# A hybrid decoder layer on eight cores: which weight slabs are kept as bf16 copies, and when rows and states are loaded

## The chip, the cores and the metric

The program runs on the 8 cores of one Trainium2 chip. Each core computes one prompt of 2048 tokens and 16 of the 128 sample tokens; every core reads all weights, and no core waits for another. The metric is the device time of the slowest core in microseconds (us). Differences of under 0.3% (6 us) count as none here, the spread of repeated runs of this kernel.

## The reference, cut to what matters

One decoder layer with three token mixers that read the same normalized row, and a feed-forward block behind them:

```python
xn = rmsnorm(x)
sc_b, sc_c, sc_x, z, xbc, dt, q, gates = split(xn @ w_in)
y_a = (sc_b * conv3(sc_c * sc_x)) @ w_sc_out                 # branch A
y_b = group_rmsnorm((ssd(silu(conv4(xbc)), dt) + d * xs) * silu(z)) @ w_ssm_out   # branch B
y_c = attention(q, mem_k, mem_v) @ w_attn_o                  # branch C
x = x + (sig(gA) * y_a + sig(gB) * y_b + sig(gC) * y_c) @ w_merge_o
x = x + (silu(rmsnorm(x) @ w_gate) * (rmsnorm(x) @ w_up)) @ w_down
y = rmsnorm(x)
```

The prompt goes through the SSD branch in chunks of 128, the sample tokens with one step of the recurrence on their own states (128 x 2048 numbers for each sample token, read and written back).

## The kernel before, in words

**Tiles and stages.** The prompt is cut into NT = 4 tiles of 512 tokens. A tile goes through the same stages each time: `xb` (SSD input, 6 slabs of weights), a long scan stage in which the `z` (4 slabs), `q` (2) and `A` (8) projections and then the `OA` stage (8 slabs: gates and output projections of branches A and C) fill the gaps of the chunked scan, then `OB` (8 slabs: gate and output projection of branch B), `mg` (the merge, 2 slabs `m`), `fg`/`fu` (feed-forward gate and up, 11 slabs `gu`) and `dn` (down, 6 slabs `d`). The sample tokens ride along: their keys and values are loaded in the scan stages of tiles 1 and 2, and their SSD states are updated in the feed-forward stages of tiles 1 and 2 (8 states each, with the last ones reaching into the next tile's `xb`), through three buffers of 1024 KB.

**The order.** `ORDER` is one list of steps written out by hand (`tile_order`). Each engine's program walks the whole list and does its own part of each step, so the list sets the order on every engine's queue. Steps that matter here: `("ldx", t, ..)` loads rows of x for the residual into `X` (SyncE, SP), `("s_w", t, ..)` the first states and the vectors that go with them (GpSimd, POOL, and SP), `("mg", t, 0, 0)` at which SP loads the next tile's rows into `Xn`, and `("fg", t, fb)` with fb from 0 to 21.

**Slabs.** All weights are f32 in HBM (`wpk`), laid out in 55 slabs per tile of 768 to 1024 KB in bf16. Three buffers `WR` of 1024 KB take them in turn. There are two ways to load one: `cast_load` on the POOL queue (L1974) reads f32 from `wpk` and converts on the way, two bytes read for each byte landed; `load_slab` on the SP queue (L2129) reads a bf16 copy from the scratch tensor `wsc`. `STORE_AT` says in which tile the copy of a slab is made: in that tile, right after the cast has landed, `store_slab` on SP (L2121) writes the buffer to `wsc`; later tiles use `load_slab`, tiles up to it `cast_load`. NT there means never: the slab is cast in all four tiles. A load of slab i is issued when TensorE (PE) starts slab i - 2, and it waits for `SLAB_DONE[i - 3]`, the last matmul on the same buffer, and, if slab i - 3 was stored, for the end of that store (`stored`). So a slab is asked for about two slabs of matmuls ahead of its use.

**Before**, the odd-numbered slabs of the tile are stored in tile 0, the even ones up to `OA` in tile 1, the even ones from `OB` on never. So tile 0 stores 27 slabs, tile 1 casts 28 and stores 14, and tiles 2 and 3 cast 14 each.

Of the kernel before, what the change touches and what calls it, by code (L numbers as in the profile page):

```python
# [15 lines left out]
NT = SEQ // T  # L16
# [49 lines left out]
TILE_SLABS = [k for k in PLAN if k[0] not in ("mk", "mv", "dt")]  # L66
# [9 lines left out]
LOAD_NO = {k: i for i, k in enumerate(LOADS)}  # L76

NCAST = len(MEM_SLABS) + len(TILE_SLABS)
STORE_AT = {k: 0 if n % 2 else 1 if k[0] in ("xb", "z", "q", "A", "OA") else NT for n, k in enumerate(TILE_SLABS)}


def from_f32(i):
# [156 lines left out]
def tile_order(t):  # L239
    o = [("dt", t)]  # L240
    for c in range(24):
        o.append(("xb", t, c))
        if t == 0 and c == 2:
            o += norm_turn("smix", 0, (0,))
        if t == 0 and c == 6:
            o += norm_turn("mem", 0, range(2))
        if t == 0 and c % 4 == 3:
            o.append(("s_xb", c // 4))
            if c in (7, 11):
                o += [("mk", c // 4 - 1, mc) for mc in range(2)] + [("mkT", c // 4 - 1, b) for b in range(4)]  # L250
            elif c in (15, 19):
                o += [("mv", c // 4 - 3, mc) for mc in range(2)]
        if t == 0 and 4 <= c < 9:
            o.append(("s_dt", c - 3))
        if t >= 2:
            o += state_units(t - 2).get(24 + c, [])
        if t in (1, 2) and c == 14:
            o.append(("s_kv", t))
        if t == NT - 1 and c == 2:
            o.append(("s_zl",))  # L260
        if c == 1:
            o.append(("dt2", t))
        if c == 3:
            o.append(("acs", t))
        if c == 5:
            o.append(("acs2", t))
            if t == 0:
                o += norm_rows("mem", 0, range(2))
        if c == 6:
            o.append(("acs3", t))  # L270
        if 3 <= c < 23:
            o.append(("xT", t, c - 3))
        if c >= 2 and c % 2 == 0:
            o += [("cv", t, c - 2), ("cv", t, c - 1)]
        if t and c < 9:
            o += final_norm(t - 1)[:7][c:c + 1]
        if t and c in (10, 12):
            o += final_norm(t - 1)[7 + (c == 12):8 + (c == 12)]
    o += [("cv", t, 22), ("cv", t, 23)]
    o += [s if s[0] in ("s_z", "s_zs", "s_yn", "s_cv", "s_cs", "s_tok", "s_sv") else (s[0], t) + s[1:] for s in scan_order(t)]  # L280
    o.append(("ldx", t, 0))
    if t == NT - 1:
        o.append(("pout",))
    for blk in range(8):
        o += [("gate", t, blk, 2), ("proj", t, blk, 2)]
        if t == NT - 1:
            o.append(("s_ob", blk))
        if t == 1 and blk in (2, 5):
            o.append(("s_p", {2: 1, 5: 2}[blk]))
        if t in (1, 2) and blk == 1:  # L290
            o.append(("s_w", t, 0))
    o.append(("ldx", t, 1))
    if t in (1, 2):
        o.append(("s_w", t, 1))
    if t == NT - 1:
        o.append(("s_mT",))
    for j in range(4):
        o.append(("mg", t, 0, j))
        if j:
            o.append(("nxm", "ffn", t, j - 1))  # L300
        if j >= 2:
            o += norm_turn("ffn", t, (j - 2,))
        o += [("mg", t, 1, j), ("nsq", "ffn", t, j), ("nvr", "ffn", t, j)]
        if j == 0 and t == NT - 1:
            o.append(("s_m",))
    o.append(("nxm", "ffn", t, 3))
    for fb in range(3):
        o += [("fga", t, fb), ("fua", t, fb)]
        if fb < 2:
            o += norm_turn("ffn", t, (fb + 2,))  # L310
    if t == NT - 1:
        o += norm_rows("sffn", 0, (0,))
    for fb in range(22):
        o += [("fg", t, fb), ("fu", t, fb)]
        if t == NT - 1 and fb == 0:
            o += norm_turn("sffn", 0, (0,))
        if t in (1, 2) and fb == 0:
            o.append(("s_dec", 8 * (t - 1)))
        if t == NT - 1 and fb % 2:
            o.append(("s_gu", fb // 2))  # L320
        if t in (1, 2) and fb >= 2:
            for i in (range(5) if fb == 2 else (fb + 2,)):
                o += state_units(t - 1).get(i, [])
        if t + 1 < NT and 9 <= fb < 21:
            o += norm_rows("mix", t + 1, range(4))[fb - 9:fb - 8]
    o.append(("dn", t, 0))
    if t + 1 < NT:
        o += norm_turn("mix", t + 1, range(4))
    o.append(("dn", t, 1))
    if t + 1 == NT:  # L330
        o += final_norm(t)
    return o
# [80 lines left out]
def st_slot(b):  # L413

    return b % 8 % 3
# [34 lines left out]
def build():  # L450
# [42 lines left out]
    def S(name):  # L493
        if name not in sems:
            sems[name] = E(nc.semaphore(name))
        return sems[name]
# [1464 lines left out]
    def pool_program(eng):  # L1961
# [22 lines left out]
        def load_state(b):  # L1984
            eng.dma_start(out=Stt[st_slot(b)], in_=st_T[b]).then_inc(S("st_ld%d" % st_slot(b)), 16)
# [9 lines left out]
        for step in ORDER:  # L1995
            kind = step[0]
# [43 lines left out]
            elif kind == "s_kv":  # L2040
                t = step[1]
                pool.wait_ge(S("fin"), 4 * t)
                for u in range(2):
                    load_kv(NSB * (t - 1) + u)
            elif kind in ("s_k", "s_v") and step[2] + 2 < NSB:
                u = NSB * (step[1] - 1) + step[2]
                pool.wait_ge(S("s_kv"), u)
                load_kv(u + 2)
            elif kind == "s_w" and step[2] == 0:
                t = step[1]  # L2050
                pool.wait_ge(S("pj_mm"), (t + 1) * 16)
                for i in range(3):
                    b = 8 * (t - 1) + i
                    if st_slot(b) < 2:
                        load_state(b)
            elif kind == "s_w":
                t = step[1]
                pool.wait_ge(S("mT"), (t + 1) * 8)
                for i in range(3):
                    b = 8 * (t - 1) + i  # L2060
                    if st_slot(b) == 2:
                        load_state(b)
            elif kind == "s_t":
                b = step[1]
                pool.wait_ge(S("s_st"), b * 4 + 4)
                eng.dma_start(out=sssmT[b], in_=Stt[st_slot(b)]).then_inc(S("so%d" % st_slot(b)), 16)
            elif kind == "s_ld":
                b = step[1]
                pool.wait_ge(S("s_tb"), b - 2)
                pool.wait_ge(S("so%d" % st_slot(b)), 16 * (st_turn(b) - 1))  # L2070
                load_state(b)
            elif kind == "s_dec":
                b = step[1]
                if b % 8 == 0:
                    pool.wait_ge(S("nxm"), NORM_NO[("ffn", b // 8 + 1, 3)] + 1)
                pool.wait_ge(S("hs_ld"), 112 + 48 * (b // 8))
                pool.wait_ge(S("st_ld%d" % st_slot(b)), 16 * st_turn(b))
                for g in range(4):
                    sv = Stt[st_slot(b)][:, g * 512:(g + 1) * 512].rearrange(h8, h=8)
                    eng.tensor_tensor(out=sv, in0=sv, in1=fap(decB[:, b, g * 8:g * 8 + 1], [[1, 8], [0, 64]]), op=ALU.mult).then_inc(S("s_sdec"), 1)  # L2080
            elif kind == "s_yn" and step[1] == 2:
                pool.wait_ge(S("s_dve"), V_DVE["gv"])
                pool.step(eng.tensor_scalar(out=gsv, in0=gsv, scalar1=1.0 / 512, scalar2=4 * EPS, op0=ALU.mult, op1=ALU.add))
                pool.after_step()
                eng.tensor_tensor(out=gsv, in0=gsv, in1=fap(mhalf[:, 0:1], [[0, 64]]), op=ALU.pow).then_inc(S("s_grs"), 1)
# [5 lines left out]
    def sp_program(eng):  # L2091
# [9 lines left out]
        def load_xn(t, j):  # L2101
            load(Xn[:, j, :], xin[t * T + j * 128:t * T + (j + 1) * 128, :], "xn_ld%d" % j)
# [42 lines left out]
        for step in ORDER:  # L2145
# [7 lines left out]
            if kind == "gate" and step[2:] == (1, 2):  # L2153
# [3 lines left out]
                sp.wait_ge(S("nxm"), max(NORM_NO[("mix", t, 3)], NORM_NO[("mem", 0, 1)]) + 1)  # L2157
                sp.wait_ge(S("BY_mm"), (t + 1) * 32)
                load_nrm(k)
            if kind == "mg" and step[2:] == (0, 0):  # L2160
                t = step[1]
                if t + 1 < NT:
                    sp.wait_ge(S("mT"), (t + 1) * 8)
                    for j in range(4):
                        load_xn(t + 1, j)
            elif kind == "fg" and step[2] == 0:
                next_nrm("ffn", step[1], "nxm", NORM_NO[("sffn", 0, 0) if step[1] == NT - 1 else ("ffn", step[1], 3)] + 1)
            elif kind == "dn" and step[2] == 0 and step[1] + 1 < NT:
# [33 lines left out]
                sp.wait_ge(S("fin"), 4)  # L2202
                load(ident1, cst[:, 0, :], "hs_ld")
            elif kind == "ldx":
                _, t, last = step
                if t == 0:
                    sp.wait_ge(S("s_sv"), 80)
                    sp.wait_ge(S("s_dve"), V_DVE["v"])
# [4 lines left out]
                else:  # L2213
                    sp.wait_ge(S("fin"), 12)
                    if last:
                        sp.wait_ge(S("s_dve"), V_DVE["mT"])
                for j in ((3,) if last else (0, 1, 2)):
                    load_x(t, j)
            elif kind == "s_w" and step[2] == 0:
                t = step[1]  # L2220
                sp.wait_ge(S("pj_mm"), (t + 1) * 16)
# [148 lines left out]
```

## Time and profile before

| what | value |
|---|---|
| median of 3 runs (lowest, highest) | 1990.96 us (1987.65, 1994.3) |
| the profiled execution | 2003.37 us; span of its slowest core, core 0: 2001.8 us |
| spans of the 8 cores | 1961.4 to 2001.8 us |
| TensorE busy | 1837.9 us, 92% of the span |
| DMA queue of POOL (casts, states, sample keys and values) | 161.30 MB, 45.4% of 16 engines |
| DMA queue of SP (copies, stores, rows) | 185.31 MB, 26.9% of 16 engines |

The profile is that of core 0. Its times run from the first instruction of the span; tile 0 takes 0 to 585 us of it (with the work on the memory tokens and the sample's first projections), tile 1 585 to 1052, tile 2 1052 to 1522, tile 3 the rest. In views of stretches a busy PE counts a matmul from start to its modelled end. "PEclk" is the granted TensorE clock as a share of 2.4 GHz, the mean of a stretch in which the clock stands at either of its two levels, 1.2 and 2.4 GHz. "DMA" is the mean busy share of the core's 16 DMA engines. MB are counted where they land, so a cast reads twice what it counts for.

### The profile page before, as it was taken

The page shows a single profiled execution, that of the slowest core. Times are in us where ns is not written, and L with a number is a line of the kernel's source. Part 1 is how long each engine was busy: PE and PEld are TensorE (multiplying, and loading weights), DVE is VectorE, ACT ScalarE, POOL GpSimd, SP SyncE. Part 2 cuts the span into 40 slices and gives each one's busy share as a digit, 9 for nine tenths or more (in the row PEclk, how much of TensorE's full clock was granted, in tenths as well). Part 3 has the DMA queues.
Part 4 walks back from the last instruction along what each step waited for, and adds up shares of the span by engine and source line. Part 5 has one row for each costly group of instructions (what it writes and reads, how often), then busy time and mean ns, then how long its engine had stood idle before and what let it go on. Part 6 is the DMA issues. An engine that isn't in the chain of part 4 may idle for free.

```text
span 2001.8 us, 37874 instructions; the slowest of 8 cores (1961.4 to 2001.8 us)
## 1 busy us (share of the span) xinstructions
PE 1837.9 (92%) x12642; PEld 917.6 (46%) x12642; DVE 977.6 (49%) x2205; ACT 901.5 (45%) x2050; POOL 428.8 (21%) x570
## 2 busy tenths in 40 slices
PE   4989989868889999988999999988999999999998
PEld 2544544333344554434444454434444445554553
DVE  4446786122125687523425488723434468743212
ACT  4446664022326666413517576512435667631211
POOL 0013432000000344202320144302321053310000
PEclk9899999989999999999999999999999999999999
DMA  9697779999997987988985555587985433365653
GB/s 214 118 178 153 138 143 167 196 191 182 184 210 185 228 201 168 215 219 191 263 233 181 147 152 143 148 206 194 240 234 183 159 101 110 106 170 138 159 121 101
DMA packets 63180, 349.03 MB, mean 174 GB/s; under 512 B 7136, under 2 KB 8800, under 8 KB 36864
## 3 DMA queue, kind: packets, MB, share of 16 engines
q0 software_dynamic: 27968, 161.30, 45.4%
q1 hardware_dynamic: 35024, 185.31, 26.9%
q8 instruction: 107, 1.75, 0.4%
q14 instruction: 81, 0.66, 0.1%
HBM read 405.21 MB, written 69.56 MB: 237 GB/s over the span
## 4 chain that ended last, share of the span: by engine, by line
PE 70%; DMA 15%; DVE 5%; issue 5%; ACT 4%; DVEq 0%; POOL 0%; ACTq 0%; SPq 0%; POOLq 0%
PE ps L761 35%; DMA WR<-wpk 9%; PE ps L1066 6%; PE ps L998 5%; PE ps L860 4%; PE ps L1015 3%; DMA wsc<-WR 3%; DMA WR<-wsc 2%; PE ps L840 2%; PE ps L766 2%; PE ps L885 1%; PE ps L887 1%; PE ps L1027 1%; PE ps L938 1%; PE ps L852 1%
## 5 line engine op out<-in xcount | busy, mean ns | idle before, releaser
L761 PE MATMUL ps<-G,WR 128*128 128x512 bf16 (+1 forms) x4160 | 936.2, 375 | 60.8 <-DMA WR<-wpk 49.5
L761 PEld LDWEIGHTS ps<-G,WR 128*128 128x128 bf16 x4160 | 394.9, 99 | 495.4 <-issue 116.5
L1974 POOL DMA_DIRECT2D WR<-wpk x115 | 63.5, 553 | 884.3 <-PE ps L766 253.5
L1559 DVE SCALAR_TENSOR_TENSOR sA<-sA,ps 128x512 f32<-128x512 f32 x96 | 65.9, 686 | 242.7 <-PE ps L1015 151.3
L1553 DVE TENSOR_TENSOR HB<-sA,ps 128x512 bf16<-128x512 f32 x88 | 60.3, 687 | 238.0 <-PE ps L761 168.8
L1351 ACT ACTIVATE Ltt<-ps,nbi 128x128 bf16<-128x128 f32 x512 | 146.5, 375 | 53.3 <-PE ps L887 52.7
L1066 PE MATMUL ps<-WR,HB 128*128 128x512 bf16 x704 | 157.4, 384 | 6.6 <-DMA WR<-wpk 6.6
L1460 ACT ACTIVATE sA<-ps 128x512 f32<-128x512 f32 x88 | 52.3, 597 | 174.6 <-PE ps L761 174.5
L998 PE MATMUL ps<-G,WR 128*128 128x512 bf16 x512 | 120.9, 379 | 5.1 <-DVE G L1797 4.6
L860 PE MATMUL ps<-WR,G 128*128 128x512 bf16 x512 | 120.3, 383 | 5.3 <-DVE HB L1559 3.2
L1015 PE MATMUL ps<-YN,WR 128*128 128x512 bf16 x512 | 117.9, 384 | 0.0
L1066 PEld LDWEIGHTS ps<-WR,HB 128*128 128x128 bf16 x704 | 68.6, 99 | 92.8 <-issue 14.8
L1226 ACT ACTIVATE G<-ps 128x512 bf16<-128x512 f32 (+2 forms) x73 | 51.7, 728 | 110.3 <-PE ps L788 80.5
L1553 DVE TENSOR_TENSOR X<-X,ps 128x512 f32<-128x512 f32 x32 | 21.9, 686 | 129.4 <-PE ps L1066 129.4
L1446 ACT ACTIVATE sA<-ps 128x512 f32<-128x512 f32 x64 | 38.2, 597 | 103.8 <-PE ps L761 83.3
L1453 ACT ACTIVATE sA<-ps 128x512 f32<-128x512 f32 x32 | 19.1, 597 | 139.5 <-PE ps L761 139.4
L2009 POOL TENSOR_TENSOR xddt<-HB,dsd 128x512 bf16<-128x512 bf16 x64 | 67.1, 1048 | 65.8 <-DVE Btok L1667 57.9
L2025 POOL TENSOR_TENSOR gst<-gst,eps 128x1 f32<-128x1 f32 x64 | 13.5, 211 | 312.7 <-ACT ynbt L1365 312.7
L1015 PEld LDWEIGHTS ps<-YN,WR 128*128 128x128 bf16 x512 | 50.9, 99 | 63.2 <-issue 4.9
L2019 POOL TENSOR_TENSOR Sf<-Sf,eac 128x512 f32<-128x512 f32 x64 | 69.5, 1087 | 37.0 <-ACT Sbf L1226 35.1
L1553 DVE TENSOR_TENSOR MCt<-Ltt,MCt 128x512 bf16<-128x512 bf16 x128 | 73.6, 575 | 7.6 <-ACT Ltt L1351 7.5
L998 PEld LDWEIGHTS ps<-G,WR 128*128 128x128 bf16 x512 | 48.6, 98 | 61.6 <-issue 7.1
(264 smaller groups left out, 2729.8 us busy)
## 6 DMA issues: line engine op xcount, KB each, us to landing
WR<-wpk POOLq DMA_DIRECT2D x73, 1024.0 KB, 11.7
WR<-wsc SPq DMA_DIRECT2D x71, 1024.0 KB, 6.3
wsc<-WR SPq DMA_DIRECT2D x27, 1024.0 KB, 11.5
WR<-wpk POOLq DMA_DIRECT2D x32, 768.0 KB, 10.1
WR<-wsc SPq DMA_DIRECT2D x32, 768.0 KB, 4.8
G<-st_ssmT POOLq DMA_DIRECT2D x12, 1024.0 KB, 13.0
sssmT<-G POOLq DMA_DIRECT2D x12, 1024.0 KB, 9.0
wsc<-WR SPq DMA_DIRECT2D x12, 768.0 KB, 8.1
```

The costliest lines, as they stand in the source:

```text
L761: ins = pe.eng.matmul(bank[:, t0:t0 + cn], w3[:, k, c0:c0 + 128], G1[:, k, t0:t0 + cn], start=k == 0, stop=k == 7)
L860: ins = pe.eng.matmul(bank[:, :], G1[:, k, j * 128:(j + 1) * 128], w3[:, k, :], start=k == 0, stop=k == 7)
L998: ins = pe.eng.matmul(bank[:, :], w3[:, k, :], src[:, k, :], start=k == 0, stop=k == 7)
L1015: ins = pe.eng.matmul(bank[:, :], w3[:, k, :], YN[:, k, :], start=k == 0, stop=k == 15)
L1066: ins = pe.eng.matmul(banks[j][:, :], hT_v[:, k0 + k, j * 128:(j + 1) * 128], w3[:, k, :], start=k0 + k == 0, stop=k0 + k == 21)
L1351: ins = act.eng.activation(out=Lt[n % 3][:, hh, :], in_=BANK[step][:, hh * 128:(hh + 1) * 128], func=AF.Exp, bias=nbi[:, h0 + hh:h0 + hh + 1])
L1460: act.eng.activation(out=sA[n % 2][:], in_=BANK[step][:, :], func=AF.Silu).then_inc(S("fg"), 1)
L1553: return dve.eng.tensor_tensor(out=out, in0=in0, in1=in1, op=op)
L1559: return dve.eng.scalar_tensor_tensor(out=out, in0=in0, scalar=scalar, in1=in1, op0=op0, op1=op1)
L1974: eng.dma_start(out=WR[i % NSLOT][:, 0:n], in_=src).then_inc(loaded(i)[0], 16)
L2009: eng.tensor_tensor(out=xdd[n % 2].rearrange(h8, h=8), in0=xs_v[:, j, g * 512:(g + 1) * 512].rearrange(h8, h=8), in1=fap(dsd4[:, j, g * 8: ...
L2019: eng.tensor_tensor(out=sv, in0=sv, in1=fap(eac4[:, 1, j, g * 8:g * 8 + 1], [[1, 8], [0, 64]]), op=ALU.mult).then_inc(S("Sdec"), 1)
```

## The change

`STORE_AT` is written anew: all `z`, `q` and `A` slabs are stored in tile 0. Of `OA`, `OB`, `m`, `gu` and `d`, those whose number n in the tile has n % 4 == 1 are: OA 1 and 5, OB 1 and 5, m 1, gu 3 and 7, d (0,0) and d (1,1). The other `OA` slabs are stored in tile 1, the rest never. `xb` is as before. Slabs whose way changes: z 0, z 2, q 0 and A 0, 2, 4, 6 (stored in tile 0 instead of tile 1), OA 3 and 7 (in tile 1 instead of tile 0), OB 3, OB 7, gu 1, gu 5, gu 9 and d (0,2) (never instead of in tile 0). Tile 0 now stores 26 slabs, tile 1 casts 29 and stores 9, tiles 2 and 3 cast 20 each.

The `X` rows are loaded one block of 128 rows (512 KB) at a time, at `OB` blocks 1, 3, 5 and after the last one, instead of three blocks ahead of `OB`. The next tile's `Xn` rows come one block at a time at `fg` steps 1, 4, 7 and 10 instead of four at the first merge step. The first three states of tiles 1 and 2 are loaded one each at `OB` blocks 1 and 4 and after `OB`, instead of two at block 1.

```diff
-STORE_AT = {k: 0 if n % 2 else 1 if k[0] in ("xb", "z", "q", "A", "OA") else NT for n, k in enumerate(TILE_SLABS)}
+STORE_AT = {k: 0 if k[0] in ("z", "q", "A") or n % 4 == 1 or k[0] == "xb" and n % 2 else 1 if k[0] in ("xb", "OA") else NT
+            for n, k in enumerate(TILE_SLABS)}
...
-    o.append(("ldx", t, 0))
     if t == NT - 1:
         o.append(("pout",))
     for blk in range(8):
...
-        if t in (1, 2) and blk == 1:
-            o.append(("s_w", t, 0))
-    o.append(("ldx", t, 1))
+        if t in (1, 2) and blk in (1, 4):
+            o.append(("s_w", t, {1: 0, 4: 2}[blk]))
+        if blk in (1, 3, 5):
+            o.append(("ldx", t, blk // 2))
+    o.append(("ldx", t, 3))
...
-            elif kind == "s_w" and step[2] == 0:
-                t = step[1]
-                pool.wait_ge(S("pj_mm"), (t + 1) * 16)
-                for i in range(3):
-                    b = 8 * (t - 1) + i
-                    if st_slot(b) < 2:
-                        load_state(b)
             elif kind == "s_w":
-                t = step[1]
-                pool.wait_ge(S("mT"), (t + 1) * 8)
...
+                t, part = step[1:]
+                if part == 1:
+                    pool.wait_ge(S("mT"), (t + 1) * 8)
+                else:
+                    pool.wait_ge(S("pj_mm"), (t + 1) * 16)
+                load_state(8 * (t - 1) + {0: 0, 2: 1, 1: 2}[part])
...
-            if kind == "mg" and step[2:] == (0, 0):
-                t = step[1]
-                if t + 1 < NT:
-                    sp.wait_ge(S("mT"), (t + 1) * 8)
-                    for j in range(4):
-                        load_xn(t + 1, j)
+            if kind == "fg" and step[1] + 1 < NT and step[2] in (1, 4, 7, 10):
+                sp.wait_ge(S("mT"), (step[1] + 1) * 8)
+                load_xn(step[1] + 1, step[2] // 3)
...
-                for j in ((3,) if last else (0, 1, 2)):
-                    load_x(t, j)
+                load_x(t, j)
```

## Rows read from the trace of the kernel before

**Rows 1.** The page: the chain that ended last, shares of the span.

```profile
PE 70%; DMA 15%; DVE 5%; issue 5%; ACT 4%; DVEq 0%; POOL 0%; ACTq 0%; SPq 0%; POOLq 0%
```

**Rows 2.** Stretches: PE, PEld, DVE, ACT, POOL busy; PEclk, DMA share, GB/s landed.

```profile
125.00:300.00 175.00, 160.78 (x1397) 87.13 (x1396) 129.96 (x271) 108.98 (x300) 61.53 (x82) 0.98 0.82 154
...
353.00:446.00 93.00, 67.45 (x313) 30.09 (x312) 22.11 (x29) 15.38 (x28) 5.80 (x11) 0.91 0.96 194
446.00:585.00 139.00, 119.54 (x575) 55.91 (x576) 25.91 (x35) 32.65 (x49) 7.91 (x15) 0.95 0.93 183
...
775.00:846.00 71.00, 67.86 (x477) 33.97 (x476) 45.23 (x75) 35.90 (x98) 22.93 (x33) 1.00 0.86 195
846.00:926.00 80.00, 66.24 (x333) 31.52 (x332) 24.28 (x35) 16.45 (x31) 12.86 (x17) 0.96 0.89 224
```

**Rows 3.** PE's waits for casts, 353 to 446, then 446 to 585: total, times, longest.

```profile
PE ps L1027 <- DMA WR<-wpk: 10.0, 2, 6.0
PE ps L761 <- DMA WR<-wpk: 9.8, 4, 4.6
...
PE ps L761 <- DMA WR<-wpk: 17.2, 7, 5.0
PE ps L1066 <- DMA WR<-wpk: 6.6, 4, 2.9
```

**Rows 4.** PE in order of time around the merge and gu 3 of tile 0.

```profile
420.02 9.52 PE L1027 MATMUL ps<-WR,HB 128*128 128x512 bf16 x32 [6.01 <-DMA WR<-wpk]
...
465.42 7.07 PE L761 MATMUL ps<-G,WR 128*128 128x512 bf16 x32 [0.50 <-DMA WR<-wpk]
```

**Rows 5.** The chain from 340 to 600, in time: the four stores in it.

```profile
359.48 15.71 DMA wsc<-WR
...
465.24 15.21 DMA wsc<-WR
...
501.42 15.25 DMA wsc<-WR
...
550.98 13.83 DMA wsc<-WR
```

**Rows 6.** DMA queues of 446 to 585: packets, MB, share of 16 engines.

```profile
q0 software_dynamic: 2276, 16.02, 74.3%
q1 hardware_dynamic: 1456, 9.31, 18.4%
```

**Rows 7.** PE's waits for slabs, 846 to 926, the two largest.

```profile
PE ps L761 <- DMA WR<-wpk: 8.9, 2, 5.4
PE ps L761 <- DMA WR<-wsc: 3.5, 2, 2.4
```

**Rows 8.** SP's DMA issues from 840 to 960: the loads of rows.

```profile
841.47 1.48 SPq L2095 DMA_DIRECT2D X<-x_prompt  x3
...
896.78 2.02 SPq L2095 DMA_DIRECT2D YN<-x_prompt  x4
```

**Rows 9.** DMA queues of 846 to 926.

```profile
q0 software_dynamic: 1296, 8.65, 53.7%
q1 hardware_dynamic: 2214, 9.21, 34.6%
```

**Rows 10.** DMA of 940 to 1010: queues, and casts with KB and us to landing.

```profile
q0 software_dynamic: 1902, 13.83, 80.8%
q1 hardware_dynamic: 583, 4.21, 18.5%
...
WR<-wpk POOLq DMA_DIRECT2D x4, 1024.0 KB, 11.9
```

**Rows 11.** Busy time of 940 to 1010, columns as in Rows 2.

```profile
940.00:1010.00 70.00, 70.00 (x379) 30.34 (x380) 28.81 (x45) 34.03 (x46) 27.59 (x33) 1.00 1.00 258
```

**Rows 12.** DMA of 1861 to 1941 (tile 3): POOL's queue, and the casts.

```profile
q0 software_dynamic: 746, 5.37, 36.1%
...
WR<-wpk POOLq DMA_DIRECT2D x4, 1024.0 KB, 8.1
```

More of the change, by code:

```diff
@@ L2048, in pool_program @@
                 load_kv(u + 2)
-            elif kind == "s_w" and step[2] == 0:
-                t = step[1]
-                pool.wait_ge(S("pj_mm"), (t + 1) * 16)
-                for i in range(3):
-                    b = 8 * (t - 1) + i
-                    if st_slot(b) < 2:
-                        load_state(b)
-            elif kind == "s_w":
-                t = step[1]
-                pool.wait_ge(S("mT"), (t + 1) * 8)
[L2059 to L2062, printed above, removed]
+            elif kind == "s_w":
+                t, part = step[1:]
[4 more added lines that the diff above has]
+                load_state(8 * (t - 1) + {0: 0, 2: 1, 1: 2}[part])
             elif kind == "s_t":
@@ L2204, in sp_program @@
             elif kind == "ldx":
-                _, t, last = step
+                _, t, j = step
+                last = j == 3
                 if t == 0:
```

## The prediction

> **What bounds the kernel now.** I read the chain that ended last first, then PE's waits, then one table of stretches to place them, and only then the DMA queues of the stretches that stood out. PE carries 70% of the chain and DMA 15% [rows 1]: this is a TensorE kernel that loses time to weights at certain places. The waits say where. In tile 0 PE waits for casts 10.0 + 9.8 us between 353 and 446 (`OB`, merge) and 17.2 + 6.6 us between 446 and 585 (feed-forward), 43.6 us in all [rows 3]; in those stretches the DMA engines are 0.96 and 0.93 busy [rows 2], so they are the bound and not the order of the loads. The granted clock there is 0.91 and 0.95: after a wait PE goes on at the lower of its two levels, 1.2 GHz, for a while (32 matmuls took 9.52 us behind a wait of 6.01 us, 7.07 us elsewhere [rows 4]). In tile 1 there are 12.4 us of such waits, from 846 to 926 [rows 7], and tile 2 repeats them at its `OB` and merge. Everywhere else PE waits for no slab worth a term. Between 940 and 1010, the feed-forward of tile 1, PE is busy for all 70 us, but the DMA engines are too: share 1.00 [rows 11]. That row is the risk in this change.
>
> **Prices.** Between 446 and 585 POOL's queue holds casts alone: 74.3% of 139 us is 103.3 us for 16.02 MB, so 6.45 us of all 16 engines for a MB that lands; SP's queue took 25.6 us for 9.31 MB, 2.75 us a MB [rows 6]. A 1024 KB slab (1.05 MB) costs 6.8 us as a cast, 2.9 us as a store or as the load of a copy.
>
> **Tile 0, `OB` to `dn`.** Six stores go: `OB` 3 and 7 (0.79 MB each), `gu` 1, 5, 9 (1.05 each), `d` (0,2) (0.92), 5.64 MB, or 15.5 us of engine time; nothing is added (the `Xn` rows leave the merge and come back in the feed-forward, inside the same two stretches). The engines were busy 0.96 x 93 + 0.93 x 139 = 218.5 of 232 us, so the time falls with the work: 15.5 / 0.94 = **16.5 us less**, say 16. What is late next: the stores that stay. Of the four in the chain, of 15.71, 15.21, 15.25 and 13.83 us [rows 5], the first three are `OB` 1, `gu` 3 and `gu` 7, which are still stored; the last, `d` (0,2), goes. `m` 1 keeps its wait too, as its buffer is freed only one slab ahead of its use. Bounds: 8 us, if only the last link counts (13.83) and the 2.1 MB of `Xn`, 5.8 us, are now in the way of the feed-forward; 44 us, if all of [rows 3] goes. I take the value by engine time, as the share in [rows 2] is nearest to it.
>
> **Tile 0, `z`, `q`, `A`.** Seven stores come, 3 x 1.05 + 4 x 0.79 = 6.3 MB, 17.3 us of engine time in a stretch of 175 us whose share is 0.82 [rows 2]; it becomes 0.92. The cover is the free sixth of the engines and the time a slab has: 14 slabs in 175 us are 12.5 us each, and a store starts when its cast lands, ahead of PE's use. **+1 us**; without the cover, at the rate of waits of the feed-forward (23.8 us in 139 at 0.93), up to +10; below nothing it can't be, as PE has no wait for slabs there to lose.
>
> **Tile 1, scan.** `z`, `q` and `A` become copies: 7 casts and 7 stores less. PE waits for no slab there, so 0 (-2 to +1, for what the engines' relief does to the sample's loads). `OA` 3 and 7 turn from copies into casts with a store, 2.1 x (6.45 - 2.75) + 2.1 x 2.75 = 13.6 us more in 71 us, of which 0.86 were busy [rows 2], 10 us free: **+1** (0 to +6).
>
> **Tiles 1 and 2, `OB` and merge.** Here the bursts go. SP put three blocks of `X` on its queue at 841.47 and four of `Xn` at 896.78 [rows 8], and two states went out together; the two waits of 8.9 us in [rows 7] are `OB` 4 and `gu` 0, each asked for right behind such a burst. Spread out, they delay one slab each less. But in place of the bursts come three casts, `OB` 3, `OB` 7 and `gu` 1. By engine time: the 80 us held 53.7% + 34.6%, 43.0 + 27.7 = 70.7 us [rows 9]; `Xn` leaves with 2.1 MB x 3.0 (27.7 / 9.21) = 6.3 us, the casts bring 2.63 x (6.45 - 3.0) = 9.1 us: 73.5 us. The stretch cannot be shorter than that, though PE alone would need about 66; at the share of 0.96 that tile 0 reached it takes 76.5. **-3.5 us a tile, -7 in both** (-6.5 to +10 each, the latter if the three casts wait as the two merge slabs of tile 0 did). What is late next is `gu` 1: its buffer comes free at the end of `m` 0, and a copy fits into what is left of the merge and `gu` 0, a cast of 11.9 us [rows 10] does not quite.
>
> **Tiles 1 and 2, feed-forward.** `gu` 5 and 9 become casts, and the last two `Xn` blocks fall here, in a stretch that is full [rows 11]. Prices there: copies 18.5% of 70 us for 4.21 MB, 3.08 us a MB; of POOL's 56.6 us, 9.64 MB are states (13.83 less four casts of 1.05), 29.7 us at the same price; the casts are left with 26.9 us, 6.4 us a MB [rows 10]. Added: 2.1 x (6.4 - 3.08) + 1.05 x 3.08 = 10.2 us a tile. The cover is the lead: a slab is asked for two slabs ahead, 14.1 us at 7.07 us a slab [rows 4] plus the states' small matmuls, and a cast lands after 11.9 [rows 10], so some 3 us are in hand; `d` (0,2) falls where the states thin out. POOL itself is in order: its multiply of a state waits for that state's load, and the next cast is issued behind it, so late states make late casts. **+5 us a tile, +10 in both** (0 to +12 each).
>
> The Trainium skill, HBM Reference, section Specifications (TRN2), says that two cores share one memory domain and that, with both streaming, each gets about 358 GB/s. In [rows 10] the core reads or writes 2 x 4.19 + 4.21 + 9.64 = 22.2 MB in 70 us, 317 GB/s, with the engines already full [rows 11], so the trace shows the ceiling lower than the page. By the page's figure the 25.4 MB after the change would need 71 us, about 1 us more a tile instead of 5; the sum below would be 8 us lower.
>
> **Tile 3.** No states, casts land after 8.1 us [rows 12] against a lead of 14: 0, but for `gu` 1 with its short lead, **+1** (0 to +3). The rows of `X` were in time.
>
> **The sum.** -16 + 1 + 0 + 1 - 7 + 10 + 1 = **-10 us**. The profiled execution took 2003.37 us, its span 2001.8, the rest 1.6 lying around it: 1993. That execution is 12.4 us above the median of the runs, 1990.96; taken off the median, **1981 us**.
>
> **Rivals.**
> 1. *Slower: the engines are full in tiles 1 and 2.* Copies are given up there for casts at more than twice the price, 6.4 against 3.08. If nothing is in hand, the feed-forward pays the 10.2 us whole, and `OB` and merge pay 5 a tile in place of winning 3.5: 20.4 + 10 - 16 + 1 + 2 = +17, **2008**. It decides from 6 or 7 us a tile on, where the gain of tile 0 is spent. For it: the share of 1.00; against it: PE has no wait for a slab there now. Chance 0.22.
> 2. *Nothing: the wrong stores go.* Three of the four stores in tile 0's chain stay, so tile 0 wins 8, the rest loses 6: **1989**. It takes in that the spread loads don't do what they say, their delay being that of the queue behind them. For it: [rows 5]; against it: each store that goes was written beside two casts and slowed both. Chance 0.18.
> 3. *Faster: the share is elastic.* Packets are stretched by crowding, and a cast costs 5.4 us a MB where there is little of it (36.1% of 80 us for 5.37 MB [rows 12]) and 6.4 to 6.45 where it is crowded. Then less crowding pays twice: tile 0 wins 22, `OB` and merge 6.5 a tile, the feed-forward loses nothing: -22 - 13 + 3 = -32, **1959**. Against it: in tiles 1 and 2 there is more crowding, not less. Chance 0.18. The share of the memory that the Trainium skill's HBM Reference gives (section Specifications (TRN2), above) speaks for this rival's third part.
>
> The forecast keeps 0.42, with a range of its own from 1973 to 1988. Faster by over 0.3% (6 us; less can't be told from no change): 0.36 of the forecast's, all 0.18 of the third, 0.04 of the second, 0.58. Slower: 0.21 of the first and 0.02 of the second, 0.23. Within: 0.19. The range from 1957 to 2004 takes in the third rival and most of the way to the first.
>
> **What would show it.** Right: PE's waits for slabs between the start of `OB` and the end of `dn` in tile 0 fall from 43.6 us to 25 to 32, that piece is 12 to 20 us shorter, and the chain still has the stores of `OB` 1, `gu` 3 and `gu` 7; no wait for slabs at `z`, `q`, `A`; in tiles 1 and 2 the waits at `OB` 4 and `gu` 0 go and one at `gu` 1 comes; new waits of 3 to 8 us for `gu` and `d` slabs between the merge and `dn`, with late states on POOL. Wrong: no new wait in those feed-forwards (third rival), waits of over 7 us a tile in them (first), or tile 0 within 8 us of now (second).

## The result and the profile after

The changed kernel is slower, by 1.1%: 2012.52 us in the median of 6 runs (2010.15 to 2021.36) against 1992.63 of the kernel before (1987.65 to 2000.2, 6 runs), a ratio of 1.0113 with a 95% interval of 1.0093 to 1.0133, so 20 us more where 10 less were forecast. Its profiled execution took 2014.11 us, the span of core 0 2012.3, the 8 cores 1989.2 to 2012.3.

The page of the changed kernel: the two large queues (packets, MB landed, share of 16 engines), the traffic of the memory, and the chain that ended last.

```profile
q0 software_dynamic: 29840, 174.01, 47.6%
q1 hardware_dynamic: 32288, 166.96, 24.6%
...
HBM read 417.92 MB, written 63.93 MB: 239 GB/s over the span
...
PE 66%; DMA 20%; DVE 5%; issue 5%; ACT 4%; DVEq 0%; POOL 0%; SPq 0%; ACTq 0%; POOLq 0%
```

The chain of [rows 1] had 70% PE and 15% DMA; now the DMA engines hold a fifth of it. Stretches of the changed kernel on core 0, columns as in [rows 2]:

```profile
125.00:300.00 175.00, 162.97 (x1415) 88.56 (x1414) 127.14 (x274) 111.03 (x304) 62.95 (x83) 0.99 0.87 192
350.00:450.00 100.00, 82.09 (x413) 40.25 (x411) 25.39 (x34) 19.65 (x34) 6.59 (x13) 0.90 0.89 175
450.00:560.00 110.00, 100.54 (x493) 45.32 (x492) 23.27 (x32) 28.49 (x43) 6.86 (x13) 1.00 0.99 184
775.00:840.00 65.00, 58.47 (x371) 28.37 (x370) 34.65 (x55) 25.35 (x68) 17.73 (x28) 0.95 1.00 208
840.00:905.00 65.00, 54.52 (x257) 24.04 (x256) 19.93 (x30) 13.39 (x26) 5.12 (x10) 0.95 0.90 207
```

and PE's waits for slabs in it (total, times, longest): tile 0 from 350 to 450 and 450 to 560; tile 1 from 720 to 836 (`OA`), 840 to 905 (`OB`, merge) and 905 to 1050 (feed-forward); the feed-forward of tile 2, 1382 to 1525; tile 3 from 1862.

```profile
PE ps L763 <- DMA WR<-wpk: 9.5, 5, 4.2
PE ps L1029 <- DMA WR<-wpk: 6.9, 2, 3.5
...
PE ps L763 <- DMA WR<-wpk: 6.9, 6, 1.9
PE ps L1068 <- DMA WR<-wpk: 2.5, 3, 1.3
...
PE ps L763 <- DMA WR<-wpk: 4.3, 1, 4.3
...
PE ps L763 <- DMA WR<-wpk: 6.2, 3, 4.9
PE ps L1029 <- DMA WR<-wpk: 2.3, 1, 2.3
...
PE ps L763 <- DMA WR<-wpk: 11.3, 2, 7.6
...
PE ps L763 <- DMA WR<-wpk: 10.8, 3, 5.6
...
PE ps L763 <- DMA WR<-wpk: 3.5, 1, 3.5
```

In tile 0 the 43.6 us of [rows 3] have become 9.5 + 6.9 + 6.9 + 2.5 = 25.8. In tile 1 the `OA` stage has a wait of 4.3, where it had none, the `OB` and merge keep 8.5 of their 12.4 us [rows 7], and the feed-forwards, which had no wait for a slab worth a term, have 11.3 and 10.8. The `OA` stage runs at a share of 1.00, where [rows 2] had 0.86.

To compare the DMA work of tile 1's feed-forward over the same slabs, take it from the issue of `gu` 2 to that of the next tile's `xb` 2. The kernel before, core 0: the whole piece, then its middle.

```profile
912.00:1052.00 140.00, 131.65 (x736) 63.81 (x737) 47.00 (x68) 45.45 (x60) 43.48 (x51) 0.98 0.87 227
...
960.00:1010.00 50.00, 50.00 (x264) 21.54 (x263) 21.81 (x33) 28.96 (x39) 19.91 (x24) 1.00 0.99 258
```

The changed kernel, core 0: the whole piece, then its middle.

```profile
903.00:1048.00 145.00, 131.86 (x728) 62.93 (x729) 47.28 (x68) 44.98 (x60) 45.25 (x54) 0.96 0.95 228
...
940.00:1000.00 60.00, 48.72 (x249) 20.56 (x248) 20.96 (x30) 27.68 (x38) 17.56 (x22) 0.94 0.98 234
```

The engines worked 140 x 0.87 = 122 us before and 145 x 0.95 = 138 after, 16 more. In the middle they were full already; there PE now idles for 11.3 of 60 us, and its clock falls to a mean of 0.94. (The 140 us of before begin with PE's waits for `gu` 0 and `gu` 1, 5.4 and 2.4 us of [rows 7], so the two lengths are not the loss; the table below has it.) The DMA of 920 to 1000 of the changed kernel says how late the casts are (KB each, median us from issue to landing): 17.6 us, where [rows 10] had 11.9.

```profile
q0 software_dynamic: 1949, 14.26, 79.2%
q1 hardware_dynamic: 981, 4.62, 19.1%
...
WR<-wpk POOLq DMA_DIRECT2D x6, 1024.0 KB, 17.6
```

**Tile by tile.** The table divides each execution at the first matmul of PE that waits for a certain slab: `xb` 0 of tile 1, then in tiles 1 and 2 `OA` 0, `OB` 0, `gu` 1 and the next tile's `xb` 0. The wait for a slab thus counts in the piece ahead of it, and those for `gu` 0 and `gu` 1 stand with the merge, as in the prediction. An entry is the length of the piece, mean of 8 cores, less that of the kernel before (mean of its two profiled executions, in tile 0 of three, with that of the control below, which leaves tile 0 as it was). The executions of before differ by 9.9 us in tile 0 and by up to 2.4 in a later piece, so tile 0 is told to some 5 us and the rest to about 1. The sum is that of one execution, and takes in tile 0's scatter and the pieces left out, tile 2's scan and `OA` (0.4 at most): for the time of a kernel the ratio counts. The kernels are those of the next section.

| kernel | tile 0 | scan, t1 | `OA`, t1 | `OB` to `gu` 0, t1 | `gu` 1 to `d`, t1 | `OB` to `gu` 0, t2 | `gu` 1 to `d`, t2 | tile 3 | sum |
|---|---|---|---|---|---|---|---|---|---|
| changed | -11.8 | +2.0 | +4.5 | +1.0 | +13.2 | -1.4 | +12.2 | +3.5 | +22.8 |
| copies_only | -23.1 | +2.6 | +3.1 | +9.6 | +9.2 | +4.5 | +9.7 | +3.7 | +19.6 |
| spread_only | +1.5 | +0.1 | +0.2 | -6.2 | +3.6 | -6.7 | +3.5 | +1.1 | -3.1 |
| zqa_spread | +5.1 | +1.3 | +0.6 | -5.3 | +3.9 | -6.2 | +4.0 | -0.2 | +3.2 |
| ffn_back | -6.8 | -0.8 | +3.8 | -1.0 | +4.3 | -1.3 | +3.2 | +3.0 | +4.5 |
| oa_ob_back | -4.2 | +1.0 | +0.6 | -5.5 | +10.2 | -4.7 | +11.3 | -0.3 | +8.5 |
| states_sp | -17.6 | +2.3 | +3.1 | -0.5 | +9.7 | -2.1 | +11.0 | +4.4 | +9.9 |
| no_state_out | -18.4 | +2.7 | +2.9 | -0.2 | -0.4 | -1.1 | -0.2 | +2.7 | -11.9 |
| before_no_state_out | +0.3 | -0.5 | -0.2 | -0.7 | -0.1 | -1.4 | -0.1 | +0.2 | -2.8 |
| xn0_after | -17.5 | +2.5 | +3.1 | +0.5 | +13.2 | -1.3 | +12.6 | +1.4 | +14.4 |
| xn0_spread | +0.2 | +0.2 | -0.2 | -5.4 | +3.8 | -6.3 | +4.0 | +0.2 | -3.2 |
| x_states_spread | 0.0 | +0.3 | +0.2 | -4.0 | -0.2 | -5.8 | 0.0 | +1.2 | -8.3 |

### The profile page after: what moved, and what is told of

Read it like the earlier page. It is cut to its first block, busy times and chain, and to the rows that moved or that the text cites. A ratio compares the mean times of both kernels' runs of the same rounds, so it can differ in the third digit from the quotient of the medians.

```text
span 2012.3 us, 37854 instructions; the slowest of 8 cores (1989.2 to 2012.3 us)
## 1 busy us (share of the span) xinstructions
PE 1838.7 (91%) x12642; PEld 916.2 (46%) x12642; DVE 971.9 (48%) x2205; ACT 901.7 (45%) x2050; POOL 437.8 (22%) x583
## 4 chain that ended last, share of the span: by engine, by line
PE 66%; DMA 20%; DVE 5%; issue 5%; ACT 4%; DVEq 0%; POOL 0%; SPq 0%; ACTq 0%; POOLq 0%
PE ps L763 32%; DMA WR<-wpk 16%; PE ps L1068 6%; PE ps L1000 4%; PE ps L862 4%; PE ps L1017 3%; DMA wsc<-WR 2%; PE ps L842 2%; PE ps L1029 2%; PE ps L768 2%; PE ps L887 1%; PE ps L889 1%; PE ps L940 1%; DMA YN<-x_prompt 1%; PE ps L854 1%
## 5 line engine op out<-in xcount | busy, mean ns | idle before, releaser
L1976 POOL DMA_DIRECT2D WR<-wpk x128 | 70.4, 550 | 830.9 <-PE ps L768 223.9
L1455 ACT ACTIVATE sA<-ps 128x512 f32<-128x512 f32 x32 | 19.1, 596 | 136.6 <-PE ps L763 136.6
L862 PEld LDWEIGHTS ps<-WR,G 128*128 128x128 bf16 x512 | 48.6, 99 | 57.4 <-issue 8.9
## 6 DMA issues: line engine op xcount, KB each, us to landing
WR<-wpk POOLq DMA_DIRECT2D x81, 1024.0 KB, 11.9
sssmT<-G POOLq DMA_DIRECT2D x12, 1024.0 KB, 12.2
```

The costliest lines, as they stand in the source:

```text
L862: ins = pe.eng.matmul(bank[:, :], G1[:, k, j * 128:(j + 1) * 128], w3[:, k, :], start=k == 0, stop=k == 7)
L1976: eng.dma_start(out=WR[i % NSLOT][:, 0:n], in_=src).then_inc(loaded(i)[0], 16)
```

## The experiments

The theories that the expectations name: the first, that casts which take the place of copies cost engine time where the DMA engines are full; the second, that the order on POOL's queue makes the casts late; the third, that the spread loads themselves cost.

### The kernel before once more

before_again: no edit.

> The kernel before, unchanged, with a profile taken on the chip of these runs, as the base of the comparisons by stage: every theory expects about 1985 us and a mean over the cores near 1972 us. If tile 0, the OB stages or the feed-forwards stand elsewhere than in the first profile by more than 5 us in the mean over the cores, the first profile was not typical and the stage losses are read against this one.

Measured: 1980.13 us, its cores from 1959.2 to 1978.5. The execution from which I predicted took 23 us more; in the mean over the cores 9.9 of them are tile 0's, and the later pieces agree to 2.4.

### The two halves of the change

copies_only: the new `STORE_AT` with the loads of before.

> The kernel before with only the new choice of copies; the loads of rows and states come in bursts as before. Theory 1 and theory 2: slower than before by more than the whole change was (20 us), 20 to 35 us, since the casts are added and the bursts stay. Theory 3 (the spread is what costs): within 6 us of before, or faster by tile 0's 16 us.

spread_only: the new loads with the `STORE_AT` of before.

> The kernel before with only the loads of rows and states spread out; the copies are as before. Theory 1 (what costs is the 13 more casts of tiles 1 to 3): the spread by itself takes away the waits at OB 4 and gu 0 of tiles 1 and 2, so 4 to 14 us faster than before. Theory 2 (POOL's queue in order: casts stand behind states and their waits): the same, 4 to 14 us faster, as no cast is added. Theory 3 (the spread itself costs, as Xn now falls into the full feed-forward): 6 us slower or more, with new waits for gu slabs in tiles 1 and 2.

Measured: copies_only 1.0142 (1.0112 to 1.0172), spread_only 1.0043 (1.0013 to 1.0074). Most of the loss is that of the copies. They gain most in tile 0, 23.1 us, and lose it nearly twice over: 2.6 and 3.1 in the scan and `OA` of tile 1, 9.6 and 4.5 from `OB` to `gu` 0, 9.2 and 9.7 in the feed-forwards, 3.7 in tile 3. The waits of copies_only at `OB` and merge, 828 to 895 on core 1, stand for it:

```profile
PE ps L762 <- DMA WR<-wpk: 11.8, 2, 7.4
```

The spread loads were expected to win 4 to 14 us, and by the ratio they lose a little. They do win where the bursts were, 6.2 and 6.7 us from `OB` to `gu` 0, but lose 3.6 and 3.5 in the feed-forwards, into which the four `Xn` blocks of a tile have moved, and something in tile 0 (below). In the changed kernel `Xn` is not even spread: SP's queue holds it behind the load of `gu` 3, and in tile 1 on core 0 three blocks go out at once, at 915.20, the fourth at 946.25. In the feed-forwards the two halves add up: 3.6 + 9.2 and 3.5 + 9.7, where the changed kernel has 13.2 and 12.2.

### z, q and A alone

zqa_spread: the spread loads, before's odd slabs, and all `z`, `q` and `A` stored in tile 0.

```diff
+STORE_AT = {k: 0 if n % 2 or k[0] in ("z", "q", "A") else 1 if k[0] in ("xb", "OA") else NT for n, k in enumerate(TILE_SLABS)}
```

> Spread loads; z, q and A all stored in tile 0; all other slabs as before (odd ones stored in tile 0, so no slab is cast more often than before). Tile 0 stores 34 slabs. Theory 1: the seven more stores of tile 0 are covered, no cast is added, so like spread_only within 4 us, faster than before by 2 to 12 us; PE waits for no slab in z, q, A of tile 0. If the seven stores are not covered, 5 to 15 us slower than spread_only, with waits for z, q or A slabs between 125 and 300.

Measured: 1.0056 (1.0031 to 1.0080), which overlaps spread_only; the 2 to 12 us that it was to win over before did not come. From the load of `z` 1 to that of `OA` 0 in tile 0 the piece is 0.1 us longer than before, and tile 1's scan wins nothing (+1.3). The seven stores that moved forward cost next to nothing there and return nothing.

### Parts of the copies undone

ffn_back: the changed kernel, with `gu` 5, `gu` 9 and `d` (0,2) stored in tile 0 again.

```diff
+STORE_AT = {k: 0 if k[0] in ("z", "q", "A") or n % 4 == 1 or k[0] in ("xb", "gu", "d") and n % 2 and k != ("gu", 1) else 1 if k[0] in ("xb", "OA") else NT
```

> The changed kernel with gu 5, gu 9 and d (0,2) stored in tile 0 as before. Theory 1: the feed-forwards of tiles 1 and 2 lose their new waits (about 10 us a tile), tile 0's feed-forward pays 3.0 MB of stores, 8 us, back: 8 to 16 us faster than the changed kernel, 4 to 12 us slower than before; casts of gu 6 and 8 in tiles 1 and 2 land 11 to 13 us after their issue instead of 20 to 23. If the loss is elsewhere (OA of tile 1, OB 3 and 7): within 5 us of the changed kernel.

oa_ob_back: the changed kernel, with `OA` 3 and 7, `OB` 3 and 7 and `gu` 1 stored in tile 0 again.

```diff
+STORE_AT = {k: 0 if k[0] in ("z", "q", "A") or n % 4 == 1 or k[0] in ("xb", "OA", "OB") and n % 2 or k == ("gu", 1) else 1 if k[0] in ("xb", "OA") else NT
```

> The changed kernel with OA 3, OA 7, OB 3, OB 7 and gu 1 stored in tile 0 as before; gu 5, gu 9 and d (0,2) are still cast in every tile. Theory 1: OA of tile 1 and the OB stages of tiles 1 and 2 lose 6 + 4 + 2 us, tile 0 pays 4.7 MB of stores, about 9 us of the 13 in engine time: 0 to 6 us faster than the changed kernel, and the losses of this part and of ffn_back's add up, with the spread, to the whole change. If OA 3 and 7 and the OB slabs are the main loss: 12 to 20 us faster.

Measured: ffn_back 1.0070 (1.0044 to 1.0096), oa_ob_back 1.0072 (1.0042 to 1.0102). Each takes the loss out where its copies are back. With `gu` 5, `gu` 9 and `d` (0,2) back the feed-forwards fall from 13.2 and 12.2 to 4.3 and 3.2, about what the spread loads alone cost there. With the others back `OA` falls from 4.5 to 0.6, and `OB` to `gu` 0 from +1.0 and -1.4 to -5.5 and -4.7, near spread_only; the feed-forwards keep 10.2 and 11.3. Each gives back part of what tile 0 had won, so that neither reaches the kernel before. Core 4 of oa_ob_back, 775 to 840, shows the `OA` stage at 0.80 in place of 1.00:

```profile
775.00:840.00 65.00, 62.80 (x418) 31.07 (x417) 37.94 (x63) 27.34 (x75) 17.26 (x26) 0.97 0.80 184
```

One expectation missed: in ffn_back the casts of the feed-forward were to land after 11 to 13 us again. On core 1 four of them from 915 to 995 land after 18.9 in the median, with the engines still 98.9% busy, at little loss. A late landing costs only what goes beyond the lead, which the next section measures.

The scan of tile 1 is 2.0 to 2.7 us longer in all kernels that cast `OA` 3 and 7 but ffn_back. Just ahead of `OA`, from 715 to 840, PE waits for ScalarE's `ynbt` for 4.0 us before, 5.0 in the changed kernel (both core 0) and 2.8 in ffn_back (core 1); why that wait shifts is open.

### Engine time, or POOL's order

states_sp: the changed kernel, with the state writes issued on SP's queue and not on POOL's.

```diff
-                pool.wait_ge(S("s_st"), b * 4 + 4)
-                eng.dma_start(out=sssmT[b], in_=Stt[st_slot(b)]).then_inc(S("so%d" % st_slot(b)), 16)
+                sp.wait_ge(S("s_st"), b * 4 + 4)
+                eng.dma_start(out=sssmT[b], in_=Stt[st_slot(b)]).then_inc(S("so%d" % st_slot(b)), 16)
```

> The changed kernel with the states written back from SP's queue instead of POOL's; the bytes are the same. Theory 2 (the casts stand behind the states in POOL's queue): the casts of gu 6, 8 and 10 in tiles 1 and 2 land 11 to 14 us after their issue instead of 19 to 23, 8 to 20 us faster than the changed kernel. Theory 1 (the engines are full, whatever the queue): within 5 us of the changed kernel; the waits for gu slabs move but their sum stays.

no_state_out: the changed kernel, which leaves out 112 of the 128 rows of each state's write.

```diff
-                eng.dma_start(out=sssmT[b], in_=Stt[st_slot(b)]).then_inc(S("so%d" % st_slot(b)), 16)
+                eng.dma_start(out=sssmT[b][0:16], in_=Stt[st_slot(b)][0:16]).then_inc(S("so%d" % st_slot(b)), 16)
```

> The changed kernel writes only the first 16 of 128 rows of each state back, so 15 MB of its writes are left out (seven eighths of sssmT). Theory 1: 7 states of 1.05 MB a tile, 20 us of engine time, leave the feed-forwards of tiles 1 and 2, whose waits for gu slabs (11 us each on core 0) go to under 3 us: 14 to 22 us faster than the changed kernel, near the kernel before. Theory 2 expects the same here; if it is neither (the waits stay), the casts themselves are too slow for two slabs of lead.

before_no_state_out: the same cut in the kernel before.

> The kernel before with only 16 of the 128 rows of each state written back; the rest of the states is left out. It is the control for the same cut in the changed kernel, where it took 24 us out of the feed-forwards of tiles 1 and 2. Theory 1 (there the room went to casts that came too late; before, PE waits for no slab in these stages): 0 to 6 us faster than before, ratio 0.997 to 1.000. Rival (the writes delay any kernel as much, by their place on the queue or by what they do to all transfers): 15 to 25 us faster, ratio 0.987 to 0.992; the cut in the changed kernel then says nothing of its casts.

Measured: states_sp 1.0095 (1.0065 to 1.0124), no_state_out 0.9978 (0.9961 to 0.9995), before_no_state_out 0.9991 (0.9975 to 1.0007). The control is what makes the second one readable: with the writes gone, the kernel before wins 0.1 us in each of its feed-forwards, the changed kernel 13.6 and 12.4 (from +13.2 and +12.2 to -0.4 and -0.2). The casts are all still there; what is gone is traffic. The feed-forward of tile 1 in no_state_out, core 5, 895 to 1028: busy and share, then PE's wait, then the DMA of 913 to 993.

```profile
895.00:1028.00 133.00, 129.43 (x747) 62.04 (x745) 45.42 (x68) 43.09 (x57) 43.60 (x53) 0.99 0.83 205
```

```profile
PE ps L763 <- DMA WR<-wpk: 2.8, 1, 2.8
```

```profile
q0 software_dynamic: 1860, 12.89, 73.0%
q1 hardware_dynamic: 985, 4.61, 16.5%
...
WR<-wpk POOLq DMA_DIRECT2D x6, 1024.0 KB, 10.2
```

At 89.5% of the engines (73.0 + 16.5) a cast lands after 10.2 us, at 98.3% (79.2 + 19.1, above) after 17.6, and PE waits 2.8 us, not 11.3. With the writes on SP's queue POOL no longer issues them, but it still waits for the loads of the states. POOL's waits in the feed-forward of tile 1, first of the changed kernel (905 to 1050, core 0):

```profile
POOL G L2075 <- DMA G<-st_ssmT: 40.3, 4, 12.0
...
POOL PTt L2075 <- DMA PTt<-st_ssmT: 5.7, 1, 5.7
```

then of states_sp (898 to 1038, core 5), and its DMA of 913 to 993:

```profile
POOL G L2071 <- DMA G<-st_ssmT: 42.5, 4, 12.3
```

```profile
q0 software_dynamic: 1400, 10.28, 61.7%
q1 hardware_dynamic: 1764, 10.13, 37.5%
...
WR<-wpk POOLq DMA_DIRECT2D x6, 1024.0 KB, 16.3
```

POOL's queue carries less there than in no_state_out (61.7% against 73.0), both queues together more (99.2% against 89.5), and the casts take 16.3 us: their lateness goes with the sum. The writes' place on POOL's queue is worth 3.5 us in tile 1 and 1.2 in tile 2.

No run takes the state loads out of POOL's order, but the trace shows that this order does not hold the casts for which PE waits in the feed-forward of tile 1, `gu` 6 and `gu` 10. POOL's issues of these two in the changed kernel, core 0 (start, us; in brackets POOL's idle time before it, and what ended it):

```profile
938.21 0.53 POOL L1976 DMA_DIRECT2D WR<-wpk  x1 [5.71 <-PE ps L763]
...
979.16 0.53 POOL L1976 DMA_DIRECT2D WR<-wpk  x1 [5.72 <-PE ps L763]
```

POOL stood ready, and PE released the buffer. On every core, in both tiles, these loads go out no later than 0.7 us behind PE's first matmul two slabs ahead, as in the kernel before. What changed is the time to landing, in tile 1 and in the mean over the cores: `gu` 6 lands after 22.6 us and `gu` 10 after 19.5, where the profile predicted from has 11.6 and 13.4. PE needs 15.9 us for the two slabs between, so the lead is 15.2; PE waits 6.4 and 3.7 us.

### The rows of Xn in tile 0

xn0_after and xn0_spread: the changed kernel and spread_only, but tile 0 issues its four `Xn` blocks at the first merge step, as before.

```diff
-            if kind == "fg" and step[1] + 1 < NT and step[2] in (1, 4, 7, 10):
+            if kind == "mg" and step[1:] == (0, 0, 0):
+                sp.wait_ge(S("mT"), 8)
+                for j in range(4):
+                    load_xn(1, j)
+            if kind == "fg" and 0 < step[1] < NT - 1 and step[2] in (1, 4, 7, 10):
```

> The changed kernel with the one edit that tile 0's four Xn blocks go out at the first merge step, as before. Theory 1: tile 0's feed-forward wins 6 to 11 us, as 2.1 MB leave it (with the new copies and the loads in bursts tile 0 was 18.4 us shorter than before, with the spread loads 7.3), all else as in the changed kernel: ratio 1.006 to 1.009. Rival (the stores that stay hold tile 0, and Xn has no part): ratio 1.010 to 1.013, tile 0 within 2 us of the changed kernel's.

> The copies of before and the spread loads, but tile 0's four Xn blocks (the rows for tile 1) go out at the first merge step, as before; in tiles 1 and 2 Xn stays spread. Theory 1 (what the spread loads alone lost, +3.7 us over the stages against before, is Xn in tile 0's feed-forward, where the DMA engines are full: +6.0 there): that piece comes back and the rest stays, so 6 us faster than with all loads spread, 0 to 4 us faster than before, ratio 0.997 to 1.001. Rival (spreading costs wherever it is done, by its waits on SP's and POOL's queues): ratio 1.003 to 1.006, as with all loads spread.

Measured: xn0_after 1.0097 (1.0072 to 1.0122), xn0_spread 1.0008 (0.9988 to 1.0029). By the ratio xn0_after can't be told from the changed kernel; xn0_spread is level with before. The piece that decides is tile 0's `gu` slabs, from the load of `gu` 1 to that of `gu` 10: with before's copies +3.8 and +4.8 us where `Xn` is spread (spread_only, zqa_spread), +0.2 and -0.4 where it is not (xn0_spread, x_states_spread); with the new copies -2.6, -3.9, -4.6 (changed, states_sp, no_state_out) against -7.5 and -7.8 (xn0_after, copies_only). So `Xn` costs some 4 us there, less than the 6 to 11 that I expected. `OB` and merge of tile 0 return nothing that shows: -5.3 in the mean of the former three, -5.6 in that of the latter two.

### X and the states spread, Xn in its burst

x_states_spread: spread_only with all `Xn` at the first merge step, in every tile.

> The copies of before; X and the first states one at a time, but all Xn at the first merge step, as before. Theory 1 (what the spread wins in tiles 1 and 2, 4.6 and 2.9 us ahead of gu 2 to 10, is the burst of Xn, which stays here): ratio 0.999 to 1.002, the stretch from OB 2 to gu 10 of tiles 1 and 2 within 2 us of before. Rival (the win is that of X and the states, asked for ahead of OB): 4 to 8 us faster than before, ratio 0.996 to 0.998, with those stretches 3 to 5 us shorter each.

Measured: 0.9995 (0.9982 to 1.0008), the same as before; the rival's ratio of 0.996 to 0.998 did not come either. My theory said that the gain of the spread loads in tiles 1 and 2 was that of `Xn`; it fell. With `Xn` in its burst `OB` to `gu` 0 is still 4.0 and 5.8 us shorter, of 6.2 and 6.7 with all loads spread, and the feed-forwards are level (-0.2 and 0.0) where spread `Xn` costs 3.6 and 3.5. So most of the gain is that of `X` and the states, and `Xn` loses more in the feed-forward than it wins at the merge. PE's waits for slabs from 850 to 1050 on core 0:

```profile
PE ps L762 <- DMA WR<-wpk: 5.0, 1, 5.0
...
PE ps L1028 <- DMA WR<-wsc: 1.3, 1, 1.3
```

The wait behind the burst stays, 5.0 us on this core; of the 8.9 + 3.5 of [rows 7] the rest is gone. The sum of the table, -8.3, is not in the time: the slowest core sets it, and the ratio's interval holds 1. No version here is faster than before by more than 0.3%; the only one whose interval lies below 1, no_state_out, leaves work out.

## Why the prediction was wrong, step by step

**Tile 0, the stores that go: right in size, with an unpriced term in it.** Forecast -16; the changed kernel, states_sp and no_state_out, with the same tile 0, have -11.8, -17.6 and -18.4, -16 in the mean. Some 4 us of `Xn`, which I had put at nothing as it stays inside the two stretches, are in that; without it xn0_after and copies_only have -17.5 and -23.1. The waits fell to 25.8 us, inside the 25 to 32 that were named. But the 43.6 us of before were those of a long tile 0: core 0 of before_again has some 32 there, so this sign shows little.

**Tile 0's `z`, `q`, `A`: right in time.** The scan of tile 0 is 0.4 us longer. The share of that stretch went from 0.82 to 0.87, not to 0.92; before_again has 0.74 there, so the share of one execution is a weak base for this step.

**Scan and `OA` of tile 1: undersized.** The prediction had 13.6 us more of engine time at `OA` and 10 free, and still took +1; the rest of that sum is 3.6, and the runs show 4.5 and 3.1 (changed, xn0_after). The scan, put at 0, has +2.0 and +2.5.

**`OB` and merge: the win was there, and the casts took it.** Forecast -3.5 a tile; measured +1.0 and -1.4. The spread loads win 6.2 and 6.7 alone. In copies_only the casts of `OB` 3 and 7, and `gu` 1 behind them, cost 9.6 and 4.5. The forecast let what leaves pay for what comes, by the mean share of the stretch.

**Feed-forward of tiles 1 and 2: the step that failed most.** Forecast +5 a tile, 12 at most; measured +13.2 and +12.2. Two errors in one term. I counted `gu` 5 and 9 and two of the four `Xn` blocks, 10.2 us of engine time, and left out `d` (0,2), as falling where the states thin out, and the other two blocks, which also go out behind PE's start of `gu` 1 (908.8 on core 0): with them it is 3.02 MB x (6.4 - 3.08) + 2.1 x 3.08 = 10.0 + 6.5 = 16.5 us; the two windows show 16. Then I took half of the shorter sum, for the lead of a slab as cover. A lead of 14 us covers a cast that takes 11.9; but where the engines are full the added work makes the cast itself land later, 17.6 us here, and the lead is gone. The control shows that it was this: with room (a share of 0.83 over the piece), the same casts cost nothing. The three casts came through whole, 10.0 us by price and 9.2 and 9.7 measured (copies_only). Of the 6.5 of `Xn` 3.6 and 3.5 came (spread_only), and of all 16.5 us 13.2 and 12.2, in oa_ob_back 10.2 and 11.3. What took the rest is not shown. A small slip in the price: 0.35 of the 9.64 MB taken for states were packets of `d` (0,1)'s cast, which makes 6.2 us a MB of the 6.4.

The Trainium skill, HBM Reference, section Specifications (TRN2), gives about 358 GB/s to each of two cores that share a memory domain. In 920 to 1000 the changed kernel landed 14.26 + 4.62 = 18.9 MB, and the six casts of 1.05 MB among them read as much again, 6.3: 25.2 MB in 80 us, 315 GB/s at 98.3% of 16 engines. So this trace too has the engines full below that figure, and the loss that was estimated by the page's figure, 1 us a tile, was 12 to 13.

**Tile 3: near the upper end.** +1 was forecast, 0 to +3; +3.5 and +1.4 came. On core 0 it is the one wait of 3.5 us, at `gu` 1, which was named for its short lead.

**The rivals.** The first one had the mechanism and the place, and its sign, waits of over 7 us a tile in the feed-forwards, came (11.3 and 10.8). Its total, +17 against the 20 measured, is in part luck: its feed-forward, 10.2 a tile, was too small, as it left out the same casts and blocks, its +5 a tile for `OB` and merge too large against +1.0 and -1.4. The second (the wrong stores go) fell, as tile 0 did win about what was forecast; the third (an elastic share) fell with the feed-forwards. Summed from the means of the changed kernel and xn0_after, tile 0 from the three kernels that share it: -16 + 2.2 + 3.8 + 0.8 + 13.2 - 1.3 + 12.4 + 2.4 is +17.5, against +20 by the medians.

## What to carry to other kernels

A stretch where the DMA engines are full and TensorE does not yet wait is at its edge: price what is added there by engine time in full, every transfer of the stretch counted, and don't let the lead of a load count as cover, since that load is what gets slower. Loads that are apart in the program's list can still go out together, when the queue's wait for something else holds the first of them. A store that goes is a gain once, the dearer load a loss in each later pass whose stretch is full; and a copy read in a stretch without waits for slabs returns nothing, as `z`, `q` and `A` showed. Before an edit, look for the mean share of a stretch and for that of its fullest part: 0.87 and 0.99 here.

## What the runs showed that I had not expected

- The same cut of traffic, 7/8 of the state writes, was worth 0.1 us a tile in the feed-forwards of the kernel before and 13.6 and 12.4 in those of the changed one.
- A cast of 1024 KB landed after 10.2 us with the engines 89.5% busy and after 17.6 with 98.3%, for the same six casts of tile 1: the last tenth of the engines' time cost 7 us of latency.
- With the queue that carries the casts at 61.7% and both queues at 99.2% a cast took 16.3 us, with 73.0% and 89.5% it took 10.2.
- Two executions of the same kernel differed by 9.9 us in tile 0 and by up to 2.4 in any later piece. The one predicted from was 4.8 above the mean in tile 0.
